# Scaling by modulation after the turn, modulation items of four parts, and another order of mixer groups

## The chip, the cores and the metric

The kernel runs on the 8 cores of one Trainium2 chip. Each core computes on its own and all of them read the same weights. The time is that of the slowest core, in device microseconds. Before the change it is 1132.71 us, the median of 3 runs (1132.02 to 1136.46).

## The reference

One step of a decoder of two layers, for 512 prompt positions and 8 samples, D = 1024, all in float32:

```python
mods = (silu(c) @ w_ada[l] + b_ada[l]).reshape(B, 1, 9, D)     # per sequence, 9 vectors a layer
for each layer l:
    f = swiglu(x * (1 + sc0) + sh0, w_ffn_in[l, 0], w_ffn_out[l, 0])
    x = layernorm(ALPHA * x + 0.5 * g0 * f)
    y = mixer(x * (1 + sc1) + sh1)      # layer 0: attention and retention heads; layer 1: short convolution
    x = layernorm(ALPHA * x + g1 * y)
    f = swiglu(x * (1 + sc2) + sh2, w_ffn_in[l, 1], w_ffn_out[l, 1])
    x = layernorm(ALPHA * x + 0.5 * g2 * f)
# swiglu(h): a, b = split(h @ w_in); (silu(a) * b) @ w_out, with D_FF = 2816
# short convolution: b, c, u = split(h @ w_in); u = c * u; z = sum of 3 taps of u over positions; (b * z) @ w_out
```

## The kernel before

A core owns 64 prompt positions, two more ahead of them (halo) and two samples: 68 rows. The first FFN and the keys and values of the first mixer it computes for all 512 columns; from there on for its 68 rows. There are six sub-layers, n = 0 to 5: n = 1 (EVEN) is the mixer of layer 0, n = 4 (ODD) the short convolution, the others are FFNs.

All weights come as 166 chunks of 1 MB (128 x 2048), in one order, STREAM. Each chunk is loaded by SP into a raw slot (L526), rounded by ACT to `w_hi` (`cut_until`, L1173), and the rest of it is put by DVE into `w_lo` (L1456). PE multiplies three times for one product, hi x hi, lo x hi and hi x lo (`parts`, L738). `lead` says how many chunks ACT and DVE are ahead of PE. The raw slots are a ring of 4 up to the first mixer's end, and of 11 later. A slot is refilled when DVE has made the chunk's `w_lo`.

The first FFN runs in three rounds over its 11 groups of 256 hidden units, (0 to 4), (4 to 8), (8 to 11). In a group g there are two weight chunks, q = 0 and 1, and for each q four columns k = 0 to 3 of four tiles, 12 products each (a "column" in what follows). After a group, ACT makes `silu`, DVE the gating, ACT and DVE the hi and lo parts. At a round's end its output products run (one chunk a group, 48 products each) and DVE adds them to x.

The modulation (`w_ada`, 18 vectors of 1024 for 3 conditions) comes as 72 items of 1 MB, in a ring of three slots, on the same queue of SP (L552). An item is multiplied after a column of group products (`ada`, L759): four parts on four groups of 32 rows of the array, each the partial sum of another K tile of the same 512 outputs. Two items make one row group; DVE adds the four partial sums and the bias in four operations (`add_bias`, L1485 to L1488), and SP stores the row into DRAM (`store_group`, L564), from where later steps load it. The gates of the first FFN are such loads (L577 to L580), after group 0, behind SP's wait for the stores (L569). Items 0 to 7 (FIRST = 4 groups) are multiplied before any product of the FFN: they are scale and shift of its input. Their sums are copied by ACT (L1196), spread over the rows by selector products (L783), and multiplied into and added to x in rows by DVE and POOL (L1531, L1538, L693); the result is turned by PE (L769) and cut into `h_hi` (ACT, L1185) and `h_lo` (DVE, L1495). Only after all of it does the first product start.

In the short convolution the groups of 512 outputs come in the order c0, u0, b0, c1, u1, b1. ACT copies c (L1414) and b (L1417), DVE makes `cu` (L1973), PE turns both (L1141), and DVE convolves (`convolve`, L1941 to L1954, taps in L1947 to L1950); ACT and DVE cut the result (L1403, L1957) for four output chunks. `prepare` (L1839) spreads norm vectors for the next sub-layer. Each engine runs its program in the order written; what is queued behind a waiting instruction waits too.

Of the kernel before, what the change touches and what calls it, by code (L numbers as in the profile page):

```python
# [59 lines left out]
ADA_ORDER = (2, 3, 0, 1) + tuple(range(4, NADA))  # L60
FIRST = 4
# [26 lines left out]
FIRST_SLOTS = (3, 0, 1, 2, 3, 0, 4, 5, 6, 7, 8, 9, 10)  # L88


def raw_slot(c):

    k = c - FREE_FROM
    if k < 0:
        return c % RAW_RING
    while k >= len(FIRST_SLOTS):
        k -= RAW_SLOTS
    return FIRST_SLOTS[k]


def before_in_slot(c):

    k = c - FREE_FROM
    return c - RAW_RING if k < 6 else None if k < len(FIRST_SLOTS) else c - RAW_SLOTS


WIDE_FROM = AT["out", 0, ROUNDS[-1][0], 0]
# [34 lines left out]

def out_tiles(n):

    return FT if n in FFN else KT
# [25 lines left out]
def const_layout():  # L171
    at = 0
    for name, width in (("ident", 128), ("sel_0", 128), ("sel_p", 128), ("bias_to", 32), ("ones", 128), ("strict", 128), ("slot_row", SLOTS * 128), ("slot_first", SLOTS * 128),
# [9 lines left out]
NFIRST = CONST["bias_to"][1]  # L183


def core_tables(core):
# [33 lines left out]
    which = np.zeros(128)  # L220
    which[PR:ROWS] = 1 + np.arange(SLOTS)
    put("sel_0", p[:, None] % 32 == which[None, :])
    put("sel_p", np.broadcast_to(p[:, None] % 32 == 0, (128, 128)))
    put("bias_to", np.broadcast_to(np.arange(32)[None, :] < 3, (128, 32)))
# [54 lines left out]
def lay_ada(w_ada):  # L279

    v = w_ada.reshape(2, 2, 4, 128, NADA // 2, 512)
    return np.ascontiguousarray(v.transpose(0, 4, 1, 3, 2, 5).reshape(NADA, 2 * 128, CHUNK)[list(ADA_ORDER)]).reshape(2 * NADA, 128, CHUNK)


INPUTS = {"x_in": (COLS, D), "c_in": (128, KT * 3), "pages_in": (1, SLOTS * NPG), "state_in": (128, SLOTS * 4 * HD),
          "conv_in": (128, KT * 2 * SLOTS), "w_fg": (128, KT * NH), "b_fg": (NH, 1), "conv_w": (128, TAPS * KT)}
# [4 lines left out]
def build_step(nc, a, out):  # L291
# [7 lines left out]
    with ExitStack() as ctx:  # L299
# [54 lines left out]
        first_mods, _ = row_of(R_G, {t: ([128, D],) for t in ("f_sc0", "f_sh0", "f_scp", "f_shp")})  # L354
        e_lng, e_lnb = row_of(R_H, {t: ([ROWS, D],) for t in ("e_lng", "e_lnb")})[0].values()
        h_turned = [put(f"h_turned{u}", [128, KT, 128], R_H + 24576 + u * 4096) for u in range(2)]
        h_rows = {0: [put(f"h_rows0{u}", [128, D], R_G + 16384 + u * 4096) for u in range(TT)]}
# [3 lines left out]
        bias_row = [put(f"bias_row{u}", [3, 512], R_T + u * 2048) for u in range(4)]  # L361
        mod_row = [put(f"mod_row{u}", [3, 512], R_T + 8192 + u * 2048) for u in range(4)]
        ada_sums = [put(f"ada_sums{u}", [128, 512], R_T + 12288 + u * 2048) for u in range(2)]
# [12 lines left out]
        for u, part in enumerate((  # L376
# [45 lines left out]
            "mixed": ([128, 4, ROWS],)})[0].values()  # L422

# [32 lines left out]
        def late(name, n, k):  # L456
# [3 lines left out]
            if name == "h_row" and n > EVEN:  # L460
                return ev(name), 2 * TT + 2 * (n - EVEN - 1) + k
# [4 lines left out]
            if n in FFN and name in HIDDEN_EVENTS:  # L466
                return ev(name), (FG * (FFN.index(n) + 1) if n else 0) + k
# [6 lines left out]
        ada_full = [ev(f"ada_full{s}") for s in range(ADA_RING)]  # L474
        row_stored = [ev(f"row_stored{u}") for u in range(4)]
        block = ctx.enter_context(nc.Block())


        def ada_items(g):

            first = 2 * FIRST + 6 * g
            return list(range(first, min(first + 6, 2 * NADA)))
# [8 lines left out]

        first_shift, first_scale = (first_vectors[:, 0:48].rearrange("p (c v t) -> p c v t", c=3, v=2)[:, :, v, :] for v in range(2))
# [8 lines left out]
        def ada_bank(q):  # L501

            g = (q - FIRST) // 3
            return (4 if q < FIRST or round_of(g) % 2 else 0) + q % 3

        def ada_made(q):

            return q - FIRST + 1
# [7 lines left out]
        def _(sp):  # L516
            next_w = [0]

            def load_chunk():

                k = next_w[0]
                if before_in_slot(k) is not None and before_in_slot(k) >= 0:
# [1522 lines left out]
```

## Time and profile before

| | us |
|---|---|
| median of 3 runs | 1132.71 |
| profiled execution, device time | 1130.51 |
| its span, slowest core (core 2) | 1128.6 |
| spans of the eight cores | 1115.3 to 1128.6 |
| PE busy | 1042.7 (92%) |
| DVE busy | 706.9 (63%) |
| ACT busy | 442.3 (39%) |
| moved by DMA | 272.33 MB, mean 241 GB/s |

The profile is of one execution on its slowest core. PE is the matmul engine, DVE the vector engine, ACT the scalar engine, POOL GpSimd, and SP issues DMAs. Durations of pipelined matmuls overlap: 12 products of 0.39 us follow each other in 2.84 us. A number in square brackets behind an instruction of a timeline is the idle time of its engine ahead of it and what ended it. The chain of waits goes back from the last instruction to what released each step.

### The profile page before, as it was taken

Reading aid. Unit: us, or ns where it says so; the run is one execution under the profiler, and the core shown is the slowest. Engines: PE = TensorE matmul, PEld = TensorE weight load, DVE = VectorE, ACT = ScalarE, POOL = GpSimd, SP = SyncE. Lnnn points to the kernel's source line nnn. Section 1 sums busy time; section 2 is a strip of 40 time slices with the busy share of each in tenths; the row PEclk is TensorE's granted clock in tenths of the full one; section 3 lists DMA queues with packets and bytes.
Section 4 is the critical chain, followed back from the end, with each engine's and each line's share of the span. In section 5 each row is a group of like instructions: output and inputs, shape, how many; then the busy total and the mean of one; then the engine's idle time right before and its main releaser. Section 6 shows DMA issues by size and latency. Waiting matters only on the chain.

```text
span 1128.6 us, 11892 instructions; the slowest of 8 cores (1115.3 to 1128.6 us)
## 1 busy us (share of the span) xinstructions
PE 1042.7 (92%) x4789; PEld 679.4 (60%) x4789; DVE 706.9 (63%) x760; ACT 442.3 (39%) x443; POOL 27.6 (2%) x38
## 2 busy tenths in 40 slices
PE   5498899999999999997999799989999999978995
PEld 1265566866667866686887357656655665545663
DVE  0645455265555455555443566389999989888986
ACT  1222122212221212236224531257776776646773
POOL 0100000000000000000000200000000000000000
PEclk9889899999999999998999865699999999988998
DMA  7988877258775277453323724579999999998960
GB/s 238 328 312 236 271 287 299 89 191 296 297 301 194 105 270 286 157 171 128 109 78 116 262 98 152 181 291 319 341 343 314 351 347 343 332 344 263 341 259 10
DMA packets 41010, 272.33 MB, mean 241 GB/s; under 512 B 6136, under 2 KB 6840, under 8 KB 9724
## 3 DMA queue, kind: packets, MB, share of 16 engines
q1 hardware_dynamic: 38716, 258.94, 66.0%
q0 software_dynamic: 2240, 12.63, 3.5%
q8 instruction: 38, 0.62, 0.2%
q14 instruction: 16, 0.13, 0.0%
HBM read 270.11 MB, written 1.44 MB: 241 GB/s over the span
## 4 chain that ended last, share of the span: by engine, by line
PE 80%; DVE 9%; ACT 4%; DMA 4%; issue 2%; SPq 0%; DVEq 0%; ACTq 0%
PE ps L738 64%; PE ps L759 6%; DVE w_lo L1456 3%; DMA ada_w<-w_ada 2%; ACT w_hi L1173 2%; PE ps L1004 1%; PE ps L1079 1%; DMA mods<-mod_row 1%; PE ps L1028 1%; PE ps L783 1%; DMA const<-t_const 1%; PE ps L1032 1%; DVE x L1858 1%; PE ps L769 1%; DVE stats L1859 1%
## 5 line engine op out<-in xcount | busy, mean ns | idle before, releaser
L1456 DVE TENSOR_TENSOR w_lo<-raw,w_hi 128x2048 fp32r<-128x2048 f32 x162 | 370.3, 2291 | 256.0 <-ACT w_hi L1173 255.3
L1173 ACT ACTIVATE w_hi<-raw 128x2048 fp32r<-128x2048 f32 x166 | 317.2, 1913 | 303.8 <-PE ps L738 282.5
L738 PE MATMUL ps<-w_hi,h_hi 128*68 128x512 f32 (+1 forms) x416 | 165.1, 397 | 7.4 <-DVE w_lo L1456 6.4
L738 PE MATMUL ps<-w_hi,h_lo 128*68 128x512 f32 (+1 forms) x416 | 164.1, 394 | 0.0
L738 PE MATMUL ps<-w_lo,h_hi 128*68 128x512 f32 (+1 forms) x416 | 163.8, 394 | 0.0
L738 PE MATMUL ps<-h_hi,w_hi 128*128 128x512 f32 x384 | 159.2, 415 | 1.4 <-DVE h_lo L1495 1.4
L738 PE MATMUL ps<-h_lo,w_hi 128*128 128x512 f32 x384 | 151.4, 394 | 0.0
L738 PE MATMUL ps<-h_hi,w_lo 128*128 128x512 f32 x384 | 151.1, 393 | 0.0
L738 PEld LDWEIGHTS ps<-h_hi,w_hi 128*128 128x128 f32 x384 | 73.0, 190 | 69.5 <-issue 54.5
L759 PE MATMUL ps<-ada_w,cond_act 128*32 128x512 f32 x576 | 78.9, 623 | 10.1 <-DMA ada_w<-w_ada 10.1
L738 PEld LDWEIGHTS ps<-w_hi,h_hi 128*68 128x68 f32 (+1 forms) x416 | 62.8, 151 | 38.9 <-DVE w_lo L1456 7.1
L738 PEld LDWEIGHTS ps<-h_lo,w_hi 128*128 128x128 f32 x384 | 72.9, 190 | 16.6
L738 PEld LDWEIGHTS ps<-w_lo,h_hi 128*68 128x68 f32 (+1 forms) x416 | 62.5, 150 | 33.4
L738 PEld LDWEIGHTS ps<-h_hi,w_lo 128*128 128x128 f32 x384 | 73.3, 191 | 13.3
L738 PEld LDWEIGHTS ps<-w_hi,h_lo 128*68 128x68 f32 (+1 forms) x416 | 62.8, 151 | 30.3
L738 PE MATMUL ps<-w_hi,hid_hi 128*68 128x512 f32 x148 | 59.8, 404 | 3.7 <-DVE hid_lo L1957 2.6
L738 PE MATMUL ps<-w_lo,hid_hi 128*68 128x512 f32 x148 | 59.3, 401 | 0.0
L738 PE MATMUL ps<-w_hi,hid_lo 128*68 128x512 f32 x148 | 59.3, 400 | 0.0
L738 PE MATMUL ps<-w_hi,g_hi 128*128 128x512 f32 x128 | 50.0, 390 | 0.2
L738 PE MATMUL ps<-w_hi,g_lo 128*128 128x512 f32 x128 | 49.8, 389 | 0.0
L738 PE MATMUL ps<-w_lo,g_hi 128*128 128x512 f32 x128 | 49.8, 389 | 0.0
L1218 ACT ACTIVATE silu_big<-ps 128x512 f32<-128x512 f32 x22 | 13.1, 596 | 92.3 <-PE ps L738 92.3
(296 smaller groups left out, 1068.4 us busy)
## 6 DMA issues: line engine op xcount, KB each, us to landing
raw<-w_all SPq DMA_DIRECT2D x166, 1024.0 KB, 12.6
ada_w<-w_ada SPq DMA_DIRECT2D x72, 1024.0 KB, 9.0
x<-x_in SPq DMA_DIRECT2D x4, 512.0 KB, 10.6
m_lng<-ln_g POOLq DMA_DIRECT2D x5, 272.0 KB, 6.3
m_lnb<-ln_b POOLq DMA_DIRECT2D x5, 272.0 KB, 9.1
m_gate<-mods POOLq DMA_DIRECT2D x5, 264.0 KB, 5.3
decay<-t_decay SPq DMA_DIRECT2D x1, 1088.0 KB, 8.7
order<-t_order SPq DMA_DIRECT2D x1, 1024.0 KB, 6.4
```

The lines of the kernel that those rows point to most:

```text
L738: mm = pe.matmul(into, l, r, start=first and step == 0, stop=final and step == 2)
L759: mm = pe.matmul(into[32 * u:32 * u + 32, :], cond_act[:, i % 2 * 4 + u, :], ada_w[i % ADA_RING][:, u, :], start=i % 2 == 0 and (u > 0 or ...
L769: mm = pe.transpose(ps[:, bank + half, t * 128:(t + 1) * 128], row[:, (4 * half + t) * 128:(4 * half + t + 1) * 128], ident)
L783: mm = pe.matmul(ps[:, 2 * (g % 2) + u, :], cst(sel), ada_sums[g % 2][:, :], start=True, stop=True)
L1004: mm = pe.matmul(ps[:, 4 + h % 2, j * ROWS:(j + 1) * ROWS], kr_t[half_of(h), h // 2, j * 128:(j + 1) * 128], qr_t[half_of(h), h // 2, :], ...
L1028: mm = pe.matmul(ps[0:ROWS, 6, columns], probs_t[h % 2][:, j, :], vf_tok[:, j, columns], start=j == 0, stop=j == TT - 1)
L1032: pe.matmul(ps[0:ROWS, 7, columns], ret[h % 2][:, j, :], vr_tok[:, j, columns], start=j == 0, stop=False)
L1079: pe.matmul(into, h_hi[:, 4 * q + t, :], part, start=q == 0 and t == 0 and half == 0, stop=False)
L1173: act.activation(w_hi[cut][:, :], raw[slot][:, :], ACT.Identity).then_inc(ev("hi_done"), 1)
L1218: act.activation(silu_big[:, u, :], ps[:, first_bank + 2 * u, :], ACT.Silu).then_inc(ev("silu"), 1)
L1456: dve.tensor_tensor(w_lo[cut][:, :], raw[slot][:, :], w_hi[cut][:, :].bitcast(F32), ALU.subtract).then_inc(ev("lo_dve"), 1)
L1858: chain(dve.scalar_tensor_tensor(own_x[:, w], own_x[:, w], ALPHA, y_weighted[:, w], ALU.mult, ALU.add))
```

## The change

- **Opening.** x is turned raw by PE into banks 4 to 7, and copied by ACT (left half of the tiles) and DVE (right half) into `x_turned`. The first eight items have eight slots of their own and are laid so that items 0 to 3 hold scale and shift of the first 512 inputs, items 4 to 7 of the others. After four items ACT copies the sums and four products with `sel_first` turn them into columns (`first_turn`); DVE scales each tile with two `tensor_scalar` (columns 0 to 65, and 68 to 511) and its two sample columns apart. Items 4 to 7 are multiplied after columns 1 and 2 of group 0, and `first_turn(1)` stands in its column 3. The first column of either chunk does the products with `h_hi` as tiles come, and those with `h_lo` behind them.
- **Modulation.** An item now holds one K tile for four rows of 512; eight items (a quad) sum up in one bank. ACT copies the bank, PE multiplies it by `fold`, DVE adds the bias once, SP stores four rows and loads the next quad's bias (256 KB). Per group there are 7 items in round 0 (3 in group 0), and 6 later (4 in the last). The gates are loaded after group 1. CUT_ADA, a list of items to be cut like weights, is empty.
- **Raw slots.** A ring of three until the last round's output products.
- **Mixer.** The groups' order is c0, u0, c1, u1, b0, b1; `cu` is turned earlier; ACT writes `up` from the bank; the taps of half 0 run at group b0, those of half 1 after the groups, in a `z` of their own; then gating and cutting.

```diff
-ODD_GROUPS = ("c0", "u0", "b0", "c1", "u1", "b1")
+ODD_GROUPS = ("c0", "u0", "c1", "u1", "b0", "b1")
-FIRST = 4
+FIRST = 8
+CUT_ADA = ()
+def ada_after():
+    plan, i = {(0, 0, 1): (4, 5), (0, 0, 2): (6, 7)}, FIRST
+    for g in range(FG):
+        steps = {0: (4, 5, 6), 10: (0, 1, 2, 4)}.get(g, (0, 1, 2, 3, 4, 5, 6) if g < ROUNDS[0][1] else (0, 1, 2, 4, 5, 6))
+        for step in steps:
+            plan[(g, step // 4, step % 4)] = (i,)
+            i += 1
...
+            def ada_load():
...
+                if i >= FIRST:
+                    sp.wait_ge(ev("ada_used"), i - ADA_RING + 1 if i >= FIRST + ADA_RING else ADA_RING)
+                sp.dma_start((first_ada[i] if i < FIRST else ada_w[i % ADA_RING])[:, :, :].rearrange("p k c -> p (k c)"), a["w_ada"][i]
+                             ).then_inc(ada_landed(i)[0], 16)
+            def store_quad(quad):
+                sp.wait_ge(ev("mod_made"), quad)
+                for u in range(4):
+                    sp.dma_start(mods[:, (4 * quad + u) * 512:(4 * quad + u + 1) * 512], mod_rows[32 * u:32 * u + 3, :]
+                                 ).then_inc(ev("row_stored"), 16)
+                if quad + 1 < QUADS:
+                    ada_bias_load(quad + 1)
...
             sp.dma_start(const[:, 0:NFIRST], a["t_const"][:, 0:NFIRST]).then_inc(ev("const_in"), 16)
+            ada_load()
+            sp.dma_start(first_columns[:, :, :, :].rearrange("p t v c -> p (t v c)"), a["b_first"]).then_inc(ev("const_in"), 16)
             for j in range(TT):
                 sp.dma_start(x[:, j, :], a["x_in"][j * 128:(j + 1) * 128, :]).then_inc(ev(f"x_in{j}"), 16)
-            w_refill(-2)
+            load_chunk()
+            for i in range(1, FIRST):
+                ada_load()
+            load_chunk()
+            for i in range(ADA_RING):
+                ada_load()
+            ada_bias_load(1)
+            load_chunk()
...
-                    if g == 0:
+                    if g == 1:
                         mods_stored(2)
                         load_rows(gate0, 2, "gates_in", rest=1)
...
+            def first_turn(half):
+                pe.wait_ge(ev("sums_copied"), half + 1)
+                for t in range(4):
+                    mm = pe.matmul(ps[:, 3, 6 * (4 * half + t):6 * (4 * half + t) + 6], ada_sums[:, 128 * t:128 * t + 128], cst("sel_first"),
+                                   start=True, stop=True)
+                mm.then_inc(ev("first_turned"), 1)
+            def fold(quad):
+                pe.wait_ge(ev("sums_copied"), quad + 2)
+                pe.matmul(ps[:, fold_bank(quad), :], cst("fold"), ada_sums[:, :], start=True, stop=True).then_inc(ev("folded"), 1)
...
+                            if g == 0 and k == 0:
+                                for t in range(4):
+                                    pe.wait_ge(ev("h_hi"), 4 * q + t + 1)
+                                    for u, part in enumerate(w(t * 512, 128)):
+                                        pe.matmul(ps[:, first_bank, :], part, big_hi[0][:, 4 * q + t, :], start=q + t + u == 0, stop=False)
...
+                                if (g, q, k, t) == (0, 0, 3, 1):
+                                    first_turn(1)
...
+            cut_until(0)
+            copy_first_sums(0)
+            high_first(0)
+            cut_until(1)
+            copy_first_sums(1)
...
+            def add_bias(quad):
+                dve.wait_ge(ev("folded"), quad)
+                dve.wait_ge(ev("bias_in"), 16 * quad)
+                if quad > 1:
+                    dve.wait_ge(ev("row_stored"), 16 * 4 * (quad - 1))
+                dve.tensor_tensor(mod_rows[:, :], ps[:, fold_bank(quad), :], ada_bias[:, :], ALU.add).then_inc(ev("mod_made"), 1)
...
+            def scale_first(half):
...
+                dve.wait_ge(ev("first_turned"), half + 1)
+                chain(dve.tensor_tensor(columns, columns, ps[:, 3, 24 * half:24 * half + 24].rearrange("p (t v c) -> p t v c", v=2, c=3), ALU.add))
+                chain(dve.tensor_scalar(columns[:, :, 1, :], columns[:, :, 1, :], 1.0, None, ALU.add))
...
+                for t in range(4 * half, 4 * half + 4):
+                    for w in (slice(0, PR), slice(ROWS, COLS)):
+                        scaled = dve.tensor_scalar(x_turned[:, t, w], x_turned[:, t, w], first_columns[:, t, 1, 0:1], first_columns[:, t, 0, 0:1],
+                                                   ALU.mult, ALU.add)
...
+            scale_first(0)
+            cut_until(1)
+            dve.wait_ge(ev("cond_cut"), 1)
+            dve.tensor_tensor(cond_cut[:, :, 3:6], cond_act[:, :, 0:3], cond_cut[:, :, 0:3].bitcast(F32), ALU.subtract).then_inc(ev("cond_cut"), 1)
+            scale_first(1)
...
-                            if half:
-                                convolve(0)
-                    convolve(1)
+                        if name == "b0":
+                            taps(0)
+                    taps(1)
+                    for half in range(2):
+                        gate_taps(half)
+                        low_mixed(half)
```

## Rows read from the trace of the kernel before

**Rows 1.** The page, busy time: engine, busy us (share of the span) xinstructions.
```profile
PE 1042.7 (92%) x4789; PEld 679.4 (60%) x4789; DVE 706.9 (63%) x760; ACT 442.3 (39%) x443; POOL 27.6 (2%) x38
```

**Rows 2.** The chain of waits, 0 to 125 us: start us, length us, what.
```profile
1.99 7.59 DMA const<-t_const
...
11.55 3.62 PE ps L759 x16
...
39.83 6.62 DVE h_rows L1531 x2
...
47.22 2.83 PE ps L769 x12
...
59.43 5.01 PE ps L738 x12
...
73.34 5.67 PE ps L738 x24
...
80.01 2.95 PE ps L738 x12
...
88.34 9.07 DMA mods<-mod_row
...
99.41 16.33 DMA ada_w<-w_ada
...
117.71 4.87 PE ps L738 x12
```

**Rows 3.** The same chain, from the answer for the whole span.
```profile
188.85 46.50 PE ps L738 x204
...
1002.93 4.33 PE ps L738 x12
```

**Rows 4.** Timeline of PE, 20 to 40 us: start, length, instruction, [idle before <-releaser].
```profile
37.02 1.98 PE L783 MATMUL ps<-ada_sums,const 128*128 128x512 f32 x4 [0.72 <-ACT ada_sums L1196]
```

**Rows 5.** Timeline of PE, 114 to 120 us.
```profile
115.78 1.93 PE L759 MATMUL ps<-ada_w,cond_act 128*32 128x512 f32 x8 [7.65 <-DMA ada_w<-w_ada]
```

**Rows 6.** Windows: length, busy us (instructions) of each engine, PE clock, DMA share, GB/s.
```profile
27.00:58.00 31.00, 14.56 (x70) 7.48 (x66) 19.13 (x20) 8.09 (x12) 5.59 (x2) 0.82 0.99 326
124.00:188.00 64.00, 64.00 (x318) 40.77 (x317) 33.91 (x41) 13.26 (x14) 0.00 (x0) 1.00 0.80 288
```

**Rows 7.** The page, DMA issues: tile, engine, count, KB each, median us to landing.
```profile
ada_w<-w_ada SPq DMA_DIRECT2D x72, 1024.0 KB, 9.0
```

**Rows 8.** Groups of DVE by form, whole span: xcount | busy us, mean ns | idle before.
```profile
L1636 DVE TENSOR_TENSOR h_lo<-h_turned,h_hi 128x512 fp32r<-128x512 f32 x8 | 5.2, 688 | 9.3 <-ACT h_hi L1249 9.3
...
L1869 DVE TENSOR_SCALAR x<-x,moments,rstd 68x512 f32<-68x512 f32 x8 | 4.0, 538 | 0.1
...
L1869 DVE TENSOR_SCALAR x<-x,moments,rstd 68x1024 f32<-68x1024 f32 x1 | 0.8, 807 | 0.0
...
L1590 DVE SCALAR_TENSOR_TENSOR first_vectors<-first_vectors 128x24 f32<-128x24 f32 x1 | 0.2, 185 | 0.0
```

**Rows 9.** A group of ACT by form, whole span.
```profile
L1249 ACT ACTIVATE h_hi<-h_turned 128x512 fp32r<-128x512 f32 x8 | 4.6, 629 | 0.0
```

**Rows 10.** Timeline of DVE, 963 to 1022 us.
```profile
983.90 2.29 DVE L1456 TENSOR_TENSOR w_lo<-raw,w_hi 128x2048 fp32r<-128x2048 f32 x1 [0.57 <-ACT w_hi L1173]
986.11 0.43 DVE L1839 COPY scale_wide<-vectors 128x528 f32<-128x528 f32 x1
...
988.41 0.45 DVE L1949 TENSOR_TENSOR z_tap<-up,conv_w 128x280 f32<-128x280 f32 x1
...
993.26 4.49 DVE L1456 TENSOR_TENSOR w_lo<-raw,w_hi 128x2048 fp32r<-128x2048 f32 x2 [1.36 <-ACT w_hi L1173]
...
1009.29 2.29 DVE L1456 TENSOR_TENSOR w_lo<-raw,w_hi 128x2048 fp32r<-128x2048 f32 x1 [0.56 <-ACT w_hi L1173]
```

**Rows 11.** Timeline of PE, 963 to 1022 us.
```profile
995.57 0.71 PE L1141 MATMUL ps<-const,b_rows 68*128 68x68 f32 x4 [5.18 <-ACT b_rows L1417]
...
1002.93 0.69 PE L738 MATMUL ps<-w_hi,hid_hi 128*68 128x512 f32 x1 [2.56 <-DVE hid_lo L1957]
```

More of the change, by code:

```diff
@@ L140, in lead, with ada_used_after, fold_after @@
     return 1 if c + 1 < WIDE_FROM else 2
+def ada_after():
[5 more added lines that the diff above has]
+            i += 1
+    assert i == ADA_ITEMS
+    return plan
+ADA_AFTER = ada_after()
+def ada_used_after(g, step):
+    return max([FIRST] + [i + 1 for (h, q, k), items in ADA_AFTER.items() for i in items if (h, 4 * q + k) <= (g, step)])
+def fold_after(g, q, k):
+    done = ada_used_after(g, 4 * q + k - 1)
+    earlier = ada_used_after(g, 4 * q + k - 2)
+    return done // KT - 1 if done > FIRST and done % KT == 0 and earlier < done else None
 def out_tiles(n):
@@ L758, in ada @@
-                for u in range(4):
-                    mm = pe.matmul(into[32 * u:32 * u + 32, :], cond_act[:, i % 2 * 4 + u, :], ada_w[i % ADA_RING][:, u, :],
-                                   start=i % 2 == 0 and (u > 0 or g >= FIRST), stop=i % 2 == 1)
-                mm.then_inc(ev("ada_used"), 1)
+                into = ps[:, ada_bank(i), :]
+                first, last = (i % 4 == 0, i % 4 == 3) if i < FIRST else (i % KT == 0, i % KT == KT - 1)
+                columns = lambda u: cond_act[:, 2 * (i % 4) + u // 2 if i < FIRST else i % KT, :]
@@ new lines, in ada @@
+                if i in CUT_ADA:
+                    at = CUT_ADA.index(i)
+                    pe.wait_ge(ev("ada_lo"), at + 1)
+                    for part in (ada_hi[at % 2], ada_lo[i % ADA_RING]):
+                        for u in range(4):
+                            mm = pe.matmul(into[32 * u:32 * u + 32, :], cond_cut[:, i % KT, :], part[:, u, :],
+                                           start=first and part is ada_hi[at % 2], stop=last and part is ada_lo[i % ADA_RING])
+                else:
+                    pe.wait_ge(*ada_landed(i))
+                    for u in range(4):
+                        mm = pe.matmul(into[32 * u:32 * u + 32, :], columns(u), (first_ada[i] if i < FIRST else ada_w[i % ADA_RING])[:, u, :],
+                                       start=first, stop=last)
@@ L1590, in _ @@
                         dve.scalar_tensor_tensor(first_scale, first_scale, 1.0, gain, ALU.add, ALU.mult).then_inc(ev("first_joined"), 1)
[L1591 removed]
                     gate_hidden(0)
[L1593 removed]
+                    for step in range(5, 7):
+                        ada_step(step)
                     gate_hidden(1)
+                    ada_step(7)
                     for u in range(2):
```

433 lines of the change are left out of this document (225 added, 208 removed).

## The prediction

> **What bounds the kernel now.** I read the page first: PE is busy 92% of the span, DVE 63%, ACT 39% [rows 1]. So time goes either where PE waits or where it is given other work. The chain of waits shows three places. (a) Until 59.43 us PE has no product. The chain passes through DMAs, the selector products L783, two row multiplications of DVE (6.62 us) and transposes (2.83 us) [rows 2]. (b) At 88.34 the chain leaves PE: a store of modulation rows that takes 9.07 us, behind which SP stands before it may load the gates, then an `ada_w` load of 16.33 us [rows 2]. PE waits 7.65 us for it [rows 5]. From then to 480 us PE waits for nothing; its pace is 5.67 us for 24 products, 2.84 for a column of twelve, and 3.95 for a column and an ada item, so an item costs 1.1 [rows 2]. (c) In the short convolution PE waits 5.18 us for `b_rows` and 2.56 for `hid_lo` [rows 11].
>
> **Opening.** In bytes, the queue in front of the products moves 326 GB/s at a share of 0.99 [rows 6], so a load of 1024 KB takes 3.22 us. The first one adds a lag: `const` is issued at 1.99 with 1.22 MB up to its end, 3.9 us at that pace, and lands at 9.58 [rows 2], 3.7 us later. I take landing = 2.0 + 3.22 per MB ahead + 3.7. The new order puts 7.10 MB up to ada item 3 (const 0.07, bias 0.02, x 2, w chunk 0, four items): 28.6 us. Items 1 to 3 no longer wait for a slot, since the first eight have eight.
> Then: the item's products at the slow pace of the start (3.62 for two, 1.8) 30.4; sums copied by ACT, 0.6 (a copy of that size is 0.63 in [rows 9]), 31.0; four selector products of two instructions, at the 0.24 of a transpose (2.83 for 12), 1.9 [rows 2], 33.0. DVE: four small operations at 0.185 and a handover, 0.9 [rows 8], 33.9. Per tile of x two `tensor_scalar`: 512 elements cost 0.538 and 1024 cost 0.807 [rows 8], which is 0.27 + 0.00053 per element, so 444 columns are 0.50 and 66 are 0.30; four tiles 3.2, 37.1. ACT's h_hi (0.63) runs beside it. Four subtractions of 0.688 [rows 8]: 39.9. The first column of products runs along and closes at 40.3. Then PE has columns 1, 2 and half of 3 (7.1), items 4 to 7 (4.4; item 7 lands at 2.0 + 35.7 + 3.7 = 41.4, in time) and the selectors (1.0): with 1.0 for slow products 53.8. The second half repeats DVE's 0.9 + 3.2 + 2.75, so the first column of the second chunk closes at 61.0. Before, that point is 73.34 + 5.67 = 79.0 [rows 2]. Gain 18.0, less 3.3 for three items that are still to come (8 are done by then, not 11). Chunk 1 lands at 2.0 + 39.0 + 3.7 = 44.7, and its cut (1.9 + 2.3) lies in DVE's wait for the second sums. So do the two small operations on `cond_cut`, which is all that the empty CUT_ADA leaves of the cut items. SP's wait for ada item 2 falls at 27, when 10 us of loads are still queued. POOL's two multiplications go; nothing waits for POOL here.
>
> **The wait at the gates.** The stores of quad 1 leave after step 5 of group 1; SP loads items 19 and 20 and only then waits for them, so the 9.07 us overlap two steps (6.8 us). The gates (1 MB in rows, in both kernels) follow, and item 21 behind them. It is issued 9.07 + 1.5 (the gates' issue) + 1.0 = 11.6 us after the stores; from the 10th us on the gates, a w chunk and item 21 itself (3 MB) need 9.7, plus the lag 3.7 and about 1 that the gates' rows lose: landed after some 24 to 25. It is wanted after 3.95 + 2.84 + 4 x 3.95 - 1.1 = 21.5. I put 3.5 us of waiting there, against 7.65 plus the slow products after it (4.87 against 2.95 for twelve, and the item's 1.93 against 1.0, [rows 2, 5]), 10.5 together. Bounds: 0 (the ring's three items cover it) and 10.5 (as now).
> Round 0 carries 7 items a group instead of 6, and 256 KB of bias per quad. Up to item 31 that is 46.8 MB (32 items, 10 chunks, x, const, gates, bias): 2.0 + 150.7 + 3.7 = 156.4 us; PE wants the last of it at about 163. It fits, with 7 us to spare. The ring of raw chunks shrinks from four to three here; a chunk lasts PE 4 x 2.84 + 3 x 1.1 = 14.7 us, and a slot is refilled two chunks before its cut is due, 29 us, above even the 16.33 of [rows 2]: nothing. The ring of three ada slots gives three steps, 11.85 us; the median landing is 9.0 [rows 7].
>
> **Items and folds.** 72 items of the same size: no change. Each of the eight quads after the first adds one product of 128x512 for `fold`, not packed into column groups. Two such products take 1.98 [rows 4], so 0.99, and with the gap that an item shows 1.1 (range 0.85 to 1.25). PE is the bound there: +1.1 each. Its wait is for ACT's copy (0.6), queued a column earlier; behind PE's wait all its products stand, but a column of 2.84 covers the copy. DVE's wait for `folded` has the gating and a cut behind it, which wait for the same column anyway. SP's for `mod_made` has two ada loads behind it, under 2 us late of 11.85.
> Also, DVE's one addition replaces four per row of 512 and lies beside products. Three folds fall in round 0, five later: +5.5 after round 0. The four K=1 bias products of the start go, in the waiting.
> Round 0 thus reaches its output products at 61.0 + 27 columns x 2.84 (76.7) + 24 items x 1.1 (26.4) + 3 folds (3.3) + 3.5 = 170.9, against 188.85 [rows 3]: -17.9. The same sum for before gives 79.0 + 76.7 + 21 x 1.1 + 10.5 = 189.3, 0.4 off.
>
> **The mixer.** PE's in-products end at 995.57 - 5.18 = 990.4 [rows 11] in both. After the cut that ends at 986.1, DVE has now: prepare 0.5, taps of half 0 (five at 0.49 [rows 10], 2.45), two cuts 4.5, prepare 0.5, taps 2.45, gating 0.6, ACT's cut 0.5, the difference 0.45: 998.1. Then the first output product, slow (4.33 [rows 3]), and the second at 1002.4, before 1002.93. The last cut before the residual depends on PE's first two output chunks: 1002.4 + 2.8, ACT 1.9, DVE 2.3 = 1009.4, before 1009.29 + 2.29 = 1011.6 [rows 10]. Gain 2.1; what is late next is this DVE chain, with both cuts ahead of the taps. The earlier `cu` and the copies that ACT takes over do not shorten it by more. Bounds: 0 and 5.2.
>
> **Sum.** -17.9 + 5.5 - 2.1 = -14.5. The profiled execution took 1130.51 (span 1128.6), so 1116.0; the median of the runs is 2.2 higher: 1118.2.
>
> **Two rules of the Trainium skill.** The half-tiles go through DVE in 0.50 and 0.30 by the rows above, which have two scalar operands per partition [rows 8]. The Trainium skill, "VectorE: DVE Perf Modes", section "The perf-mode tier table", puts fp32 `tensor_scalar` from SBUF in the 2x class, 1227 ns for 2048; an estimate from that is 0.39 and 0.20 for the two, 0.8 us less per half, 1.7 in all. The rows decide, since 0.00053 per element is the same slope.
> The loads move 326 GB/s here [rows 6]. The Trainium skill, "HBM Reference", section "Specifications (TRN2)", allows a core about 358 GB/s; item 3 would then land 2.1 us earlier (an estimate from that page). The row decides.
>
> **Rivals.** R1, round 0 is held by its transfers. For: 7 items a group, and before, with 6, the stretch 124 to 188 moves only 288 GB/s at a share of 0.80 [rows 6]. Against: PE never waits there, so that figure is demand. If no more could be had, 46.8 MB take 170.4 + 5.7 = 176.1, and round 0 would end near 178.9, 8.0 later: 1126. R2, the ring of three is too short, and this ends slower. Every load of round 0 would land as late as the one at 99.41, 16.33 us [rows 2], against 11.85 for three steps: 4.5 us for each three of 21 items, 31.4. 1118.2 + 31.4 - 3.5 = 1146. It decides from a landing of 14.4 us on, where seven turns of the ring lose the 18.0 that the rest gains. For: SP's stores and bias loads stand ahead of the ada loads, in a fuller queue. Against: the 16.33 was behind 1 MB of gates. R3, the better ends meet: no wait at the gates (-3.5), folds of 0.85 (-2.0), and an opening at PE's full pace (0.8 off the item, 1.0 off the products): 1111. R4, PE stays slow through the whole first chunk, since it waits between columns and items there: 3 columns at 5.01 instead of 2.84 [rows 2] are 6.5, of which 1.0 is counted: 1124.
>
> **Chances.** Forecast 0.60 (within 1114 to 1122), R3 0.14, R4 0.07, R1 0.12, R2 0.07. What a measurement tells from no change is 0.5%, 1127.0 to 1138.4. R1 spreads over that bound. Faster 0.83, same 0.10, slower 0.07. Range 1107 to 1130: the forecast, R3, R4 and most of R1.
>
> **What would show it.** First product of L738 near 35, `first_turned` twice near 33 and 54; the fourth ada item's landing at 28.6. Round 0's output products at 171. A PE wait on `ada_w` of 0 to 5 us in group 2. Eight fold products of about 1 us in PE's line. In the mixer one PE wait of about 7.6 us on `hid_lo` in place of two. I am wrong if PE waits for `ada_w` or `w_lo` many times in round 0, or the mixer's span does not shrink.

## The result and the profile after

The changed kernel takes 1125.7 us (median), against 1132.44 for the kernel before in the same job. The ratio is 0.9939, 95% interval 0.9924 to 0.9955: 6.9 us faster, at least 5.1 and at most 8.6. I had predicted 1118.2, a gain of 14.5 by my sum. The sign and the range hold, and the gain is a little under half of what I worked out. In some executions the cores of one die show a lower granted clock and take longer; the ratios, here and below, leave out the executions in which this shows, and the rows of experiment 5 are of cores that it did not reach. The profiled execution took 1125.21 (before 1130.51), with a span of 1122.8 on core 2.

The page of the changed kernel, busy time (engine, busy us, share of the span, instructions):

```profile
PE 1039.6 (93%) x4797; PEld 679.5 (61%) x4797; DVE 618.7 (55%) x649; ACT 447.3 (40%) x456; POOL 22.1 (2%) x36
```

DVE lost 88 us of work, and PE only 3 [rows 1]. The engine that was relieved is not the one that sets the end, so the gain has to come from waits.

The chain of waits of the changed kernel, 0 to 60 us (start us, length us, what):

```profile
7.71 21.95 DMA ada_w<-w_ada
29.70 1.98 PE ps L816 x8
32.35 1.89 PE ps L824 x8
36.51 3.75 PE ps L871 x8
40.26 0.94 PE ps L875 x4
41.20 2.74 PE ps L792 x12
...
52.24 0.80 PE ps L824 x8
...
58.90 0.50 PE ps L875
```

Against [rows 2], where the first product (L738, now L792) stood at 59.43: the fourth item (L816 is `ada`) is in at 29.70, the selector products (L824) run at 32.35, the first column closes at 41.20, the second selectors are done at 53.04, and the first column of the second chunk closes at 59.40. Before, that point was 79.0. The opening gives what I expected of it.

The same chain, 60 to 182 us:

```profile
67.31 10.66 DMA ada_w<-w_ada
78.02 1.93 PE ps L816 x8
79.95 3.53 PE ps L792 x12
...
109.41 1.91 ACT w_hi L1251
111.34 2.30 DVE w_lo L1585
113.66 0.36 SPq L580
114.06 13.19 DMA ada_w<-w_ada
127.29 1.93 PE ps L816 x8
129.22 4.41 PE ps L792 x12
...
149.71 2.21 DVE w_lo L1585
...
152.31 10.89 DMA ada_w<-w_ada
163.24 1.94 PE ps L816 x8
...
180.59 0.86 PE ps L831 x2
181.45 18.61 PE ps L792 x82
```

Three times in round 0 the chain leaves PE for an item's load. Before, it did so once [rows 2, 5]. PE waits 11.1 us in these three places (waits of PE, 58 to 200 us: us in total, times, longest us):

```profile
PE ps L816 <- DMA ada_w<-w_ada: 11.1, 3, 4.7
```

This is the slowest core; on the other seven the same waits are 6.7 to 10.5 us. Behind each wait of the slowest core the item takes 1.93 instead of 1.00, and the twelve products 3.53, 4.41 and 3.57 instead of 2.95. That is 2.8 and 2.7, so 16.6 us in all where my sum has 3.5. Round 0's output products start at 181.45, against 188.85 before [rows 3] and 170.9 predicted.

What stands before the second and the third of those loads in the chain is the second thing to read: `w_hi` of ACT, `w_lo` of DVE, and then SP at L580, which is the load of a weight *chunk*. The item's load is queued behind it. The first of them has the same ahead of it in SP's timeline, below. SP's waits say how often (all waits of SP, 57 to 190 us: us in total, times, longest us):

```profile
SPq L602 <- PE ps L816: 61.0, 18, 9.2
SPq L580 <- DVE w_lo L1585: 38.8, 6, 15.1
```

L602 is the item load waiting for its slot, as it should. L580 is SP standing at a chunk load until DVE has made a `w_lo`. In that time the item slots that come free are not refilled. The kernel before has such waits too, and more in all, though none above 7.8 us (the same waits of SP before):

```profile
SPq L526 <- DVE w_lo L1456: 47.9, 7, 7.8
```

So the standing alone does not cost PE time. It comes to cost time with what the change brought beside it: seven items a group, a raw ring of three, an opening that ends earlier, a small load waited for ahead of one cut (below). Which of these does it is not shown. SP's timeline shows the longest case in the changed kernel (start, length, instruction; a group runs from its first issue to its last):

```profile
47.81 19.45 SPq L580 DMA_DIRECT2D raw<-w_all  x3
67.31 3.21 SPq L602 DMA_DIRECT2D ada_w<-w_ada  x3
```

Three item loads go out one behind the other at 67.31, although PE had used the first of the three slots at 60.4. The `w_lo` for which SP stood comes late because two small loads stand in front of it. ACT waits for `conv_old` until 62.1 before it makes the chunk's `w_hi`, ready at 64.2, and DVE's work on `page_ids`, in only at 63.5, ends at 64.6. So `page_ids` costs 0.4 us there, and the rest is ACT's wait. Before, ACT made the `w_hi` of this place at 58.55, with no such wait ahead of it. Timeline of ACT, then of DVE:

```profile
62.12 0.26 ACT L1309 ACTIVATE fg_hi<-fg_raw 128x64 fp32r<-128x64 f32 x1 [5.01 <-DMA conv_old<-conv_in]
62.28 1.90 ACT L1251 ACTIVATE w_hi<-raw 128x2048 fp32r<-128x2048 f32 x1
```

```profile
63.52 0.18 DVE L1682 CAST page_f<-page_ids 128x16 f32<-128x16 int32 x1 [4.68 <-DMA page_ids<-pages_in]
...
64.62 2.29 DVE L1585 TENSOR_TENSOR w_lo<-raw,w_hi 128x2048 fp32r<-128x2048 f32 x1
```

**Theory A**: the items are late because one queue in order carries both kinds of load, and the chunk load waits. **Rival B**: the bytes of round 0 bound it (7 items a group, 334 GB/s at a share of 1.01 from 98 to 108 us). **Rival D**: it is the gates' 1 MB at 106 to 108. **Rival C**, seven items instead of six a group, was not run alone: with six, a quad of items would lie across two rounds, and its bank belongs to the next one. A raw ring of four in the changed kernel was not run either.

### The profile page after: what moved, and what is told of

Same layout as the page of the kernel before. It is cut to its first block, busy times and chain, and to the rows that moved or that the text cites. A ratio compares the mean times of both kernels' runs of the same rounds, so it can differ in the third digit from the quotient of the medians.

```text
span 1122.8 us, 11729 instructions; the slowest of 8 cores (1114.6 to 1122.8 us)
## 1 busy us (share of the span) xinstructions
PE 1039.6 (93%) x4797; PEld 679.5 (61%) x4797; DVE 618.7 (55%) x649; ACT 447.3 (40%) x456; POOL 22.1 (2%) x36
## 4 chain that ended last, share of the span: by engine, by line
PE 77%; DVE 9%; DMA 5%; ACT 4%; issue 2%; SPq 1%; DVEq 0%; ACTq 0%
PE ps L792 63%; PE ps L816 6%; DMA ada_w<-w_ada 5%; DVE w_lo L1585 3%; ACT w_hi L1251 2%; PE ps L1080 1%; PE ps L1155 1%; PE ps L1104 1%; PE ps L1108 1%; PE ps L831 1%; DVE x L2000 1%; DVE stats L2001 1%; PE ps L1121 1%; PE ps L1036 1%; PE ps L1130 0%
## 5 line engine op out<-in xcount | busy, mean ns | idle before, releaser
L792 PE MATMUL ps<-w_hi,h_hi 128*68 128x512 f32 (+1 forms) x416 | 164.9, 396 | 7.5 <-DVE w_lo L1585 6.6
L792 PE MATMUL ps<-w_hi,h_lo 128*68 128x512 f32 (+1 forms) x416 | 163.8, 394 | 0.0
L792 PE MATMUL ps<-w_lo,h_hi 128*68 128x512 f32 (+1 forms) x416 | 163.4, 393 | 0.0
L792 PE MATMUL ps<-h_hi,w_hi 128*128 128x512 f32 x376 | 156.3, 416 | 0.0
L792 PE MATMUL ps<-h_hi,w_lo 128*128 128x512 f32 x376 | 147.7, 393 | 0.0
L792 PE MATMUL ps<-h_lo,w_hi 128*128 128x512 f32 x376 | 147.6, 393 | 0.0
L792 PEld LDWEIGHTS ps<-h_hi,w_hi 128*128 128x128 f32 x376 | 71.3, 190 | 70.8 <-issue 58.1
L816 PE MATMUL ps<-ada_w,cond_act 128*32 128x512 f32 x576 | 82.4, 649 | 28.1 <-DMA ada_w<-w_ada 28.1
L792 PEld LDWEIGHTS ps<-w_hi,h_hi 128*68 128x68 f32 (+1 forms) x416 | 62.6, 151 | 38.8 <-DVE w_lo L1585 7.3
L792 PEld LDWEIGHTS ps<-w_lo,h_hi 128*68 128x68 f32 (+1 forms) x416 | 62.4, 150 | 33.3
L792 PEld LDWEIGHTS ps<-h_lo,w_hi 128*128 128x128 f32 x376 | 71.2, 189 | 16.2
L792 PEld LDWEIGHTS ps<-w_hi,h_lo 128*68 128x68 f32 (+1 forms) x416 | 62.7, 151 | 30.0
L792 PEld LDWEIGHTS ps<-h_hi,w_lo 128*128 128x128 f32 x376 | 71.4, 190 | 12.9 <-issue 0.2
L1711 DVE TENSOR_TENSOR gated_big<-silu_big,ps 128x512 f32<-128x512 f32 x22 | 15.1, 688 | 104.2 <-PE ps L792 101.4
L792 PE MATMUL ps<-w_hi,hid_hi 128*68 128x512 f32 x148 | 59.4, 401 | 7.1 <-DVE hid_lo L2104 6.0
L792 PE MATMUL ps<-w_hi,hid_lo 128*68 128x512 f32 x148 | 59.1, 399 | 0.0
L792 PE MATMUL ps<-w_lo,hid_hi 128*68 128x512 f32 x148 | 59.0, 399 | 0.0
L792 PE MATMUL ps<-w_hi,g_hi 128*128 128x512 f32 x128 | 50.6, 395 | 0.0
L792 PE MATMUL ps<-w_hi,g_lo 128*128 128x512 f32 x128 | 49.8, 389 | 0.0
L792 PE MATMUL ps<-w_lo,g_hi 128*128 128x512 f32 x128 | 49.8, 389 | 0.0
```

The source lines that it names most:

```text
L792: mm = pe.matmul(into, l, r, start=first and step == 0, stop=final and step == 2)
L816: mm = pe.matmul(into[32 * u:32 * u + 32, :], columns(u), (first_ada[i] if i < FIRST else ada_w[i % ADA_RING])[:, u, :], start=first, stop ...
L1711: dve.tensor_tensor(gated_big[:, u, :], silu_big[:, u, :], ps[:, first_bank + 2 * u + 1, :], ALU.mult).then_inc(ev("gated"), 1)
```

## Experiments

Each run was timed beside the kernel before. Differences from the changed kernel are differences of the two ratios; each ratio is good to about 0.15%, 1.7 us, and a difference of two of them to about 2.3 us. The slowest core is often another one, so for the main readings the range over the eight cores is given as well. (My expectations of the second job give 6.5, 2.8 and 5.3 us for the first three parts, from medians; by the ratios they are 7.0, 2.8 and 6.1.)

**1. SP's order.**

```diff
                     for q in range(2):
-                        w_refill(AT["in", 0, g, q])
+                        if (g, q) == (0, 0) or g >= ROUNDS[0][1]:
+                            w_refill(AT["in", 0, g, q])
                         for k in range(4):
...
                                     ada_load()
+                            if g < ROUNDS[0][1] and (g, q) != (0, 0) and k == 1:
+                                w_refill(AT["in", 0, g, q])
```

> In the first round of groups SP issues the chunk load, which waits for VectorE's w_lo of the chunk after the present one, behind the two item loads of products 1 and 2 of a half group instead of ahead of all four; nothing else differs from the changed kernel. Theory A (the items are late because SP's queue is in order and stands at that wait while a slot of the ring of three is long free): TensorE's three waits for ada_w between 58 and 200 us, 11.1 us in total with a longest of 4.7, shrink to 3 us or less, the twelve slow products behind them go back to 2.95 us each, and the output products of round 0 start 8 to 14 us before 181.45; the time is 1112 to 1118. Theory B (the queues' bandwidth bounds this stretch, 330 GB/s between 78 and 108 us): the same bytes land at the same rate, the waits stay at 9 to 12 us in total, wherever they fall, and the time stays within 2 us of 1125.7. A chunk that now comes too late would show as waits for w_lo instead of ada_w.

Measured: 1118.1 us, ratio 0.9877 (0.9862 to 0.9893), 0.62% or 7.0 us below the changed kernel. Waits of PE and of SP (PE 58 to 200 us, SP 57 to 190):

```profile
PE ps L819 <- DMA ada_w<-w_ada: 6.3, 2, 5.4
SPq L580 <- DVE w_lo L1588: 4.0, 2, 2.2
```

On this core SP stood 4.0 us at chunk loads in this stretch (13 to 15 us on the other seven, where the changed kernel has 39 to 51), PE waited for no `w_lo`, and PE's waits for items are 6.3 us (4.9 to 6.6 over the cores). The first output product of round 0 starts at 169.8 to 174.3 us over the cores, against 172.8 to 180.9. So A is shown to be a cause in the changed kernel: the same bytes, the same ring and the same work, with one queue in another order, give 7.0 us. It is not the whole cause. I had expected 3 us or less of waits. The rest reads as follows (chain of waits of this run):

```profile
69.19 14.42 DMA ada_w<-w_ada
...
108.13 16.10 DMA ada_w<-w_ada
124.27 1.94 PE ps L819 x8
126.20 4.78 PE ps L795 x12
```

Now no `w_lo` stands ahead of these two loads. PE has just used the slot, the load goes out at once, and it needs 14.4 and 16.1 us. Three steps of an item and a column are 11.85.

**2. A ring of four.** The fourth slot is the raw slot that stands empty until round 2.

```diff
-ADA_RING = 3
+ADA_RING = 4
...
-ada_w = [put(f"ada_w{s}", [128, 4, 512], R_ADA + s * KB8) for s in range(ADA_RING)]
+ada_w = [put(f"ada_w{s}", [128, 4, 512], R_ADA + s * KB8 if s < 3 else R_RAW + (RAW_RING - 1) * KB8) for s in range(ADA_RING)]
...
```

> The ring of the ada items gets a fourth slot (the raw slot that stands empty until round 2), and the opening's last item goes into a slot of it; SP's order stays. Theory A: an item's load now has one product more of lead (about 4 us on a landing of 9 to 14), so the 11.1 us of waits for ada_w between 58 and 200 us shrink to 0 to 4 and the time is 1111 to 1118. Theory B (bandwidth): a deeper ring moves no byte faster once the stretch is full; the first wait (4.06 us) goes and the later ones stay, 6 us or more in total, and the time is 1120 to 1126. Theory C (the seven items of a group, against six before, are too many for the loads as such) reads as B here.

Measured: 1121.8 us, ratio 0.9914 (0.9900 to 0.9927), 2.8 us below the changed kernel, little more than two ratios can resolve. Waits of PE, 58 to 200 us (6.8 to 8.5 over the cores):

```profile
PE ps L816 <- DMA ada_w<-w_ada: 7.3, 2, 4.2
```

These are B's numbers, 6 us or more of waits and 1120 to 1126, and not the ones that I gave for A. They do not speak for B alone, though: SP still stands 39 us at chunk loads, and the slot that was added is refilled behind the same wait: the chain of this run again has `w_lo`, SP's chunk load and a load of 16.64 us in a row. Here a deeper ring did not replace a queue that moves.

**3. The gates later.**

```diff
-                    if g == 1:
+                    if g == 3:
                         mods_stored(2)
...
-                    if g == 2:
+                    if g == 3:
                         dve.wait_ge(ev("gates_in"), 16 * 4)
```

> The 1 MB of gate rows is loaded after group 3 of round 0 instead of after group 1, and VectorE's halving of it goes with it. Rival D (the waits come from the gates' bytes at 106 to 108 us): the waits of 4.68 us at 127 and 2.3 us at 163 shrink to under 1 us each and the time falls by 5 to 7 us to 1119 to 1121. Theory A: the loads of those items are issued late with or without the gates, so at most the 1 us that SP stands at the stored rows goes: the waits stay at 9 to 11 us in total and the time is 1124 to 1127.

Measured: 1124.2 us, ratio 0.9936 (0.9915 to 0.9957), the same as the changed kernel. Waits of PE, 58 to 200 us:

```profile
PE ps L816 <- DMA ada_w<-w_ada: 7.2, 5, 3.9
PE ps L792 <- DVE w_lo L1585: 3.8, 1, 3.8
```

The waits for items are 1.3 to 7.2 us over the cores, against 6.7 to 11.1, and of the 7.2 on this core 4.1 lie before 100 us, ahead of the place from which the gates were taken. So the gates' bytes are a cause of the later waits, and A's 9 to 11 us did not stay. But PE then waits 3.6 to 5.1 us for `w_lo`, which DVE makes behind its wait for the gate rows, and the time is the same. What is saved in one place is paid in the other.

**4. No fold products.**

```diff
-                            if fold_after(g, q, k) is not None:
-                                fold(fold_after(g, q, k))
...
-                dve.wait_ge(ev("folded"), quad)
+                dve.wait_ge(ev("sums_copied"), quad + 2)
...
-                dve.tensor_tensor(mod_rows[:, :], ps[:, fold_bank(quad), :], ada_bias[:, :], ALU.add)
+                dve.tensor_tensor(mod_rows[:, :], ada_sums[:, :], ada_bias[:, :], ALU.add)
```

> The fold product of each quad after the opening is left out; VectorE adds the bias straight from ScalarE's copy of the sums. In this kernel each quad's sums already stand in the rows that are stored, so the products only copy them. The folds measured 0.86 us each in the trace, eight of them in the whole kernel, and one waited 1.37 us for ScalarE's copy at 470 us. If they are on the path as I priced them, round 1's output products start 2.5 to 3.5 us earlier relative to round 0's than now, and the time is 1117 to 1120 (8 x 0.86 + 1.37 = 8.3 less); if the waits for items take that time back in round 0, it is 1119 to 1122.

Measured: 1119.3 us, ratio 0.9885 (0.9870 to 0.9900), 6.1 us below the changed kernel. From round 0's output products to the first mixer's start PE needs 5.9 us less, as five folds of 0.86 and the one wait of 1.4 make 5.7. The three folds of round 0 gave nothing: its first output product starts at 172.2 to 181.8 us over the cores, against 172.8 to 180.9, and the waits for items are 8.7 to 13.1 us instead of 6.7 to 11.1. What was taken off PE in this stretch came back as a wait.

**5. Order and late gates together.** Experiments 1 and 3 in one kernel.

> SP's order as in the run with the chunk load behind the item loads, and the 1 MB of gate rows loaded after group 3 instead of group 1. With the order alone (1118.1, ratio 0.988) two waits for ada_w are left, 6.3 us in all: an item load of 14.4 us that was issued the moment its slot came free, at 69 us, and one of 16.1 us at 108 us, where the gates travel (227 GB/s at a share of 0.97). If those two are transfers crowded out by others (bytes, not issue), the second goes with the gates and comes back at most in part at their new place: 2 to 4 us of waits before 165 us, 1115 to 1117. If the rest of the waits too is an issue that comes late, nothing changes: 6 us of waits, 1118. A wait for gate_p ahead of the drains of round 0 would be the new cost.

Measured: ratio 0.9905 (0.9875 to 0.9936), which is too wide to rank it. Of the six executions that it is taken from one took 1134.1 us and the others 1118.6 to 1119.8, which is where the order alone stands. All waits of PE on core 3, whose mean clock is 0.940, 58 to 200 us:

```profile
PE ps L795 <- DVE w_lo L1588: 5.8, 1, 5.8
```

PE waits there for no item at all between 58 and 164 us, and 0 to 1.3 us on cores 4 to 7, where the order alone left 4.9 to 6.6 and the late gates alone 1.3 to 7.2. It then waits 5.8 us for `w_lo` behind the gate rows. So the long wait that the order left, 5.4 us behind the load issued at 108 us, is the gates', by the bytes that travel, and the second of my two readings in the expectation falls, though its time, 1118, is the one that came. The other wait that the order left, 1.0 us at 83 us, lies before the gates are issued at 102 us. It is not theirs, and waits of its size stay on three of cores 4 to 7.

**6. Order, ring of four and no folds.**

> SP's order with the chunk load behind the item loads, a ring of four, and no fold products, together. Against the changed kernel each alone gave -6.5 (order), -2.8 (ring) and -5.3 (folds) by the ratios. If the three are independent they sum to 14.6: 1110. If lead time is what the order and the ring both bought, their gains overlap, yet no item is waited for after 60 us: round 0 then costs its products alone, and its output products start at 59.4 + 105 = 165 to 167 us; 1106 to 1109. If bytes bound what the order left (share 1.0 from 68 to 98 and 108 to 128 us), the ring adds nothing to the order's gain, the waits stay at 5 to 9 us (more without the folds, which gave the queues 0.9 us each), and the time is 1112 to 1114.

Measured: 1108.8 us, ratio 0.9789 (0.9774 to 0.9803): 17.0 us below the changed kernel, 23.9 below the one before. The parts alone sum to 15.9, so within what the ratios resolve they add up. PE waits 4.7 us for items (2.8 to 6.1 over the cores), 4.0 of it at 121 to 125 us. The time is that of my second reading, but its condition, no wait after 60 us, did not come.

**7. The same, gates after group 3.**

> The same three and the late gates as well. If bytes are the last bound of round 0, moving 1 MB out of its fullest stretch is worth its 3 us: 1108 to 1111, below the run without it by 1 to 4 us. If not, it is equal to that run within 1 us, or slower by up to 4 us where the drains of round 0 come to wait for the gate rows (the run with only the gates late had w_lo 3.8 us late at 187 us, because VectorE stood at the gates).

Measured: 1111.0 us, ratio 0.9809 (0.9796 to 0.9822), 2.3 us above the run before, as the last of my three readings has it. These two tell what the gates cost. Windows 106 to 120 us on core 0, first of run 6, which loads the gates there, then of run 7, which does not (length, busy us of PE, PEld, DVE, ACT and POOL, PE clock, DMA share, GB/s):

```profile
106.00:120.00 14.00, 14.00 (x71) 8.75 (x70) 2.98 (x2) 1.91 (x1) 0.00 (x0) 1.00 1.01 244
```

```profile
106.00:120.00 14.00, 14.00 (x73) 8.35 (x75) 2.97 (x2) 2.17 (x2) 0.00 (x0) 1.00 1.00 338
```

The queues are full in both and move 3.42 MB in one and 4.73 in the other. The missing 1.32 MB are 3.9 us at 338 GB/s, on top of the 3.1 us that 1 MB would take anyway. In run 7 no item is waited for from 58 us on (on two other cores 1.0 and 1.6 us are left). Its output products start at 161.7 (group of PE by tile, first and last start):

```profile
L795 PE MATMUL ps<-w_hi,g_hi x128: 389/389/795, 161.7 to 375.3; 128*128 128x512 f32 x128
```

My own sum without waits and folds gives 61.0 + 76.7 + 26.4 = 164.1, and with the measured 59.4 in place of 61.0 it gives 162.5. Then DVE holds `w_lo` 7.7 us behind the gate rows (chain of waits of run 7):

```profile
166.57 10.37 DMA gate_p<-mods
176.97 0.69 DVE gate L1745
...
178.26 2.21 DVE w_lo L1586
```

**8. The same, gates after group 2.**

> Order, ring of four, no folds, and the gate rows loaded after group 2 (the combination so far with them after group 1 took 1108.8, ratio 0.979, and with them after group 3 1111.0, 0.981), halved in VectorE's stream after group 3's gating. With the gates after group 3 no item was waited for up to 161.5 us, but w_lo then came 7.7 us late, since VectorE stood at the gate rows (their landing took 10.4 us, behind the last quad's rows). Theory: after group 2 they are there before the drains; they still cost the queues their time (227 GB/s at a share of 1.01 while they travel, against 342 without them), so 0 to 4 us of the 4.7 us wait come back: 1104 to 1108. Rival: the queues are full from 68 us on, so wherever the gates go the same wait follows; then 1108 to 1110, equal to the run with them after group 1.

Measured: 1108.5 us, ratio 0.9784 (0.9766 to 0.9803), equal to run 6. PE waits 5.6 us for items, now with the longest at 156. The rival is right as far as the ratios resolve: after group 1 or after group 2, the place of the gates made no difference. After group 3 DVE waits for the gates themselves.

**9. As 8, with the ring of three.**

> The same as the run before it with the ring of three. If what the ring of four bought alone (2.8 us) was lead against SP's late issues, the order has bought it already, and this is within 1 us of that run. If landings of 11 to 18 us at a full share need the fourth slot by themselves (three slots give 3 x 3.95 = 11.9 us from issue to use at the pace of one item for every 12 products), it is 3 to 6 us slower, with waits for ada_w of 3 us or more before 175 us.

Measured: 1110.0 us, ratio 0.9803 (0.9784 to 0.9822), 2.2 us above run 8, with overlapping intervals, and between my two readings, within 1 us and 3 to 6 us. PE waits 7.4 us in five places (2.9 to 7.4 over the cores, against 3.5 to 5.6 in run 8). Round 0's first output product starts at 165.8 to 170.7 us, against 165.9 to 171.1, so the traces of the two do not show a difference there.

**10. As 6, with the ring of three.**

> Order and no folds, ring of three, gates after group 1 as in the changed kernel. The three parts together gave 16.9 us against the changed kernel, and each alone 6.5, 2.8 and 5.3, sum 14.6. If the ring's share of the combination is 2.8 or more, this run is at 1111.5 to 1114; if the ring gives nothing once the order is mended, it is at 1108 to 1110.

Measured: ratio 0.9812 (0.9791 to 0.9833), 2.6 us above run 6, and with a median of 1111.0 between the two ranges that I gave. Here the traces show it as well: waits for items of 4.9 to 6.8 us over the cores against 2.8 to 6.1, and the first output product at 167.9 to 171.9 against 166.4 to 169.8. By the ratios both pairs give 2 to 3 us for the fourth slot, as it gave alone, but neither pair is resolved by itself and only one is borne out by its traces. That the slot still gives something once the order is mended is likely, and not shown.

**11. The mixer alone**, its part of the change on the kernel before.

> The kernel before with only the mixer's part of the change (order c0,u0,c1,u1,b0,b1, the mixed rows turned in its new place, the second z). In the changed kernel's trace the mixer takes 1.9 us less than before (4.6 us up to the first half's statistics, 2.7 us of which was given away ahead of it); I predicted 2.1. Theory: 1129 to 1131 on this chip, a ratio to the kernel before near 0.998. Rival: the mixer's gain is an accident of what the transfers do at that place once the rest runs 5 us earlier; then the ratio is 1.000 or above.

Measured: 1128.7 us, ratio 0.9963 (0.9950 to 0.9976): 4.2 us faster (2.7 to 5.7). I expected 2.1. Chain of waits of this run:

```profile
1021.13 3.13 PE ps L1080 x8
1024.26 1.39 PE ps L1083 x4
1025.65 1.85 PE ps L1080 x8
1027.51 0.92 PE ps L1083 x4
```

On this core the first mixer starts 2.2 us later than before and the short convolution's first half has its statistics only 0.7 later, so 1.5 are won up to there. Then the first products behind the next norm take 7.29 us instead of the 8.42 of before, chain lines L1079 and L1082 there (3.65, 1.71, 2.13 and 0.93): 1.1 more. The rival, an accident of timing, falls: the gain is there with the rest of the kernel as it was. These rows account for 2.6 of the 4.2 us; where the rest lies is open.

## Why the prediction missed

**The opening** held. First selectors done 34.24 (33.0 predicted), first column 41.20 (40.3), second selectors 53.04 (53.8), first column of the second chunk 59.40 (61.0). The landing of item 3, 28.6 by my rule of bytes and lag, was 29.66. DVE's two parts of a tile took 0.50 and 0.31 us, against 0.50 and 0.30 by the rows.

**The step that failed is the wait at the gates and, with it, the sentence on the ring of three.** I put 3.5 us of waiting in round 0, all of it behind the gates, and wrote of the rest that three slots give 11.85 us against a median landing of 9.0 [rows 7]. It measured 16.6, slow products included: 7.1 at the gates, where I had 3.5, and 9.5 in two places where I had nothing. I had named it as a sign of being wrong that PE waits for `ada_w` many times in round 0. Three things are wrong in it:
- I took each item's load as issued when its slot is free. I had listed what SP does ahead of the items at the gates and at the stores ("under 2 us late"), and never its wait at a chunk load. Between 57 and 190 us SP stands at a chunk load six times, 38.8 us in all. Mending only this gave 7.0 us (run 1). I had even said of the raw ring of three that it costs nothing. PE waited 0.2 us for its chunks up to 500 us, so through them it cost nothing; the waits came through the items queued behind the chunk loads. What a ring of four would have saved there was not run.
- I took the median landing of the whole span for a stretch in which the queues are full. Where PE waited in round 0 it was 10.7 to 13.2 us, and 14.4 and 16.1 in run 1. R1 and R2 had this; I gave them 0.12 and 0.07, because in [rows 6] the share was 0.80. That row was of six items a group. Seven fill the rest: the changed kernel has 0.91 from 58 to 175 us, and run 7 reaches 333 GB/s at 0.98 from 58 to 160.
- I let the gates' rows lose "about 1" us. They lose 3.9 (run 7).

My bytes fit only in part. Run 7 shows round 0 at its output products by 161.7 without one wait for an item, but it has the gates' 1 MB behind round 0's items, and they hold the queues for 7.0 us (3.1 + 3.9). With them inside, runs 6 and 8 keep 2.8 to 6.1 us of waits on every core, so the "7 us to spare" were not there. The sum also holds only for queues that are never idle. In the changed kernel they idle while SP stands (windows of the changed kernel, columns as in run 7):

```profile
58.00:68.00 10.00, 9.90 (x52) 5.20 (x50) 4.69 (x10) 3.21 (x5) 0.00 (x0) 1.00 0.73 267
...
148.00:158.00 10.00, 10.00 (x54) 5.50 (x53) 3.91 (x4) 1.58 (x1) 0.00 (x0) 1.00 0.49 170
...
58.00:175.00 117.00, 105.81 (x498) 62.67 (x497) 28.95 (x32) 21.81 (x23) 0.00 (x0) 0.94 0.91 290
```

The measured 1125.7 is close to the 1126 that I gave for R1, transfers that hold round 0. That is luck: run 1 moves the same bytes and is 7.0 us faster.

The Trainium skill, "Trainium Kernel Development and Optimization", section "Key Constraints", says that DMAs issued from several engines share the same 16 DMA engines, and that issuing from more than one saves only the sequencer's issue time. In the changed kernel the issue of an item takes 0.33 us in the median, and the standing at a semaphore ahead of it up to 15.1. Moving that wait within one queue was worth 7.0 us, so the order saved more than issue time. No run here issues these loads from a second queue.

**Folds** were priced at 1.1 each and took 0.86, with one wait of 1.4 for ACT's copy. After round 0 that is 5.7 against the 5.5 predicted, and the first mixer starts 2.0 us earlier than before where round 0 had ended 7.4 earlier.

**The mixer**: one wait of 5.97 us for `hid_lo` and 0.68 for `b_rows` instead of 2.56 and 5.18 [rows 11], 1.9 us up to the statistics against 2.1 predicted. What I left out is behind it: the first products behind the next norm run in 7.32 us instead of 8.42. The granted clock of 1014 to 1029 us is 0.89, before 0.77. What turned the clock there was not tested.

**The balance of the traces.** Round 0's end −7.4 instead of −17.9; up to the first mixer +5.4 instead of +5.5; from there to the end −3.8 instead of −2.1; span −5.8. My sum was −14.5, so 8.7 us are missing in the span: 13.1 more of waiting, less 1.6 in the opening, 1.0 in cheaper folds and pace, 0.1 up to the mixer, and 1.7 in the mixer and behind it. The time itself missed by 1125.7 − 1118.2 = 7.5.

## What to carry over

Where one queue in order carries two streams of loads, price a stream's lead from the moment its load can be *issued*: go through the queue's order by hand and add every wait that stands ahead of it, also those of the other stream. Here a fourth slot covered little while the queue stood, and the chunk load did better behind the item loads that wait for nearer events. When a change raises the demand in one stretch, compare with the landing times and the rate at a full share, not with the span's median; and do not count on what an instruction saves on PE in such a stretch, as the three folds show. The version with the queue's order, a fourth slot and no fold products takes 2.1 to 2.2% off the kernel before, some 3.5 times what the change itself gives.

## What the hardware showed

The gate rows, 1 MB in all and most of it copied from one row of 4 KB in DRAM to many partitions, hold the queues for over twice the time of their bytes (7.0 us against 3.1): with them the queues move 244 GB/s on core 0 (253 on core 2) instead of 338 at the same full share. The packets of 106 to 120 us, first of run 6 (core 2), then of run 7 (core 0):

```profile
DMA packets 643, 3.55 MB, mean 253 GB/s; under 512 B 83, under 2 KB 83, under 8 KB 337
```

```profile
DMA packets 649, 4.74 MB, mean 338 GB/s; under 512 B 72, under 2 KB 72, under 8 KB 72
```

Some 250 of run 6's packets are between 2 and 8 KB, and in run 7 none are. The count of packets is the same, the bytes are not. The Trainium skill, "DMA: Bandwidth & Descriptors", section "Specifications", sets 512 B as the least transfer for the full rate. These packets are larger than that. By that rule they would move at the full rate, 338 GB/s by run 7, and by the rows they do not. Whether it is their size or that they all read the same rows was not told apart.

Also, each of the three waits of PE in round 0 of the changed kernel cost more than its length: with the slow item and the slow products behind it, 4.06 us of waiting became 5.6, and 4.68 became 7.1 (1.93 − 1.00 and 4.41 − 2.95 on top).
